# Group norm of the state-space passes: sums spread by TensorE, reciprocal of the full tile, gathered row ends

### What does this kernel compute?

```python
def causal_conv(xpad, conv_w, conv_b):              # xpad: 3 old rows, then the new ones
    out = conv_b
    for i in range(4):
        out = out + xpad[:, i:i + t] * conv_w[i]
    return jax.nn.silu(out)

xs, Bm, Cm = split(causal_conv(xbc_pad, conv_w, conv_b))
y, h = ssd_chunked(xs, Bm, Cm, dt, A)               # samples: ssd_recurrent, from the state h0
y = (y + d_skip * xs) * jax.nn.silu(z)
yg = y.reshape(b, t, 8, 256)                        # 8 groups
yg = yg * lax.rsqrt(jnp.mean(yg * yg, axis=-1, keepdims=True) + EPS)
m_o = yg.reshape(b, t, 2048) * ssm_norm_w
conv_prompt = xbc[:, -3:]                           # the raw tiles' last rows are outputs too
conv_sample = xbc_pad[:, -3:]
```

### What does the change do?

The sum of squares becomes two products of a 128x128 matrix of ones with the 128x260 halves of the squares, which leave the sum on every partition; `spread_norm` and the copy after it go from the passes. ScalarE takes the root of the full 128x520 tile, VectorE the reciprocal in two halves of 128x260 between the steps of the recurrence, and `norm` follows in the third step. GpSimd gathers the four raw tiles' last columns into one 128x44 tile, `tails`, which one product with the identity turns. The old rows are loaded as 96x128 and turned once. The stores of the convolution state become eight per pass, the loads four.

```diff
             def step_aux(g, prev):
-                pe.wait_ge(S("scl_in"), 48 * g + 48)
+                pe.wait_ge(S("scl_in"), 64 * g + 64)
                 pe.wait_ge(S("dense_read"), 6 * g + N_SSM + 4)
                 if prev:
                     pe.wait_ge(S("h_done"), 4 * g)
-                for i in range(4):
-                    mm = pe.transpose(ps[0:11, 5, i * P:(i + 1) * P], raw[:, i, SEQ:SEQ + 11], ident)
-                mm.then_inc(S("ctok_done"), 1)
-                for i in range(4):
-                    mm = pe.transpose(ps[:, 4, i * 24:(i + 1) * 24], scl[:, i * P:(i + 1) * P], ident[0:24, 0:24])
+                pe.wait_ge(S("dconv_steps"), 8 * g + 1)
+                pe.matmul(ps[0:44, 5, 0:P], tails[:], ident, start=True, stop=True).then_inc(S("ctok_done"), 1)
+                mm = pe.transpose(ps[:, 4, 0:96], scl, ident[0:96, 0:96])
...
             def step_norm(g):
                 pe.wait_ge(S("sqg_added"), g + 1)
-                sum_squares(pe, g + 1, sqg[:, 0, :])
+                for h in range(2):
+                    mm = pe.matmul(ps[:, 6 + h, 0:TH], ones, sqg[:, 0, h * TH:(h + 1) * TH], start=True, stop=True)
+                mm.then_inc(S("norm_summed"), 1)
...
                 D(1)
-                if prev:
-                    spread_norm(pe, g)
                 step_turn(g, prev)
...
+            def root_group(g):
+                act.wait_ge(S("norm_summed"), g + 1)
+                if not isinstance(g, int) or g > 1:
+                    act.wait_ge(S("ssm_ready"), 2 * g - 2)
+                act.activation(two(rbg), tile_out(3), ACT.Sqrt, scale=1.0 / 256,
+                               bias=eps[:, 0:1]).then_inc(S("norm_root"), 2)
...
-                act.activation(ctok[0:11, :], ps[0:11, 5, :], ACT.Copy).then_inc(S("ctok_ready"), 1)
+                act.activation(ctok, ps[0:44, 5, 0:P], ACT.Copy).then_inc(S("ctok_ready"), 1)
                 if prev:
-                    root_norm(act, g, 256)
+                    root_group(g)
...
+            def recip_half(g, h):
+                v.wait_ge(S("norm_root"), 2 * g + 2)
+                v.reciprocal(rbg[:, h * TH:(h + 1) * TH], rbg[:, h * TH:(h + 1) * TH]).then_inc(S("norm_recip"), 1)
...
             def group(g, prev, more):     # VectorE
...
-                if prev:
-                    norm(g - 1)
                 v.wait_ge(S("turned"), g + 1)
...
                 for c in range(4):
                     v.wait_ge(S("y_done"), 4 * g + c + 1)
...
                     if c < 2:
                         masked(g, c + 2)
+                        if prev:
+                            recip_half(g, c)
...
+                    if prev and c == 2:
+                        norm(g - 1)
...
             def group(i, prev):           # GpSimd
                 if prev:
                     add_squares(i - 1)
+                g.wait_ge(S("dense_read"), 6 * i + N_SSM + 4)
+                if prev:
+                    g.wait_ge(S("ctok_done"), i)
+                ends = raw[:, :, SEQ:SEQ + 11]
+                g.tensor_tensor(tails[:].rearrange("p (i t) -> p i t", t=11), ends,
+                                ones[:, 0:44].rearrange("p (i t) -> p i t", t=11), ALU.mult).then_inc(S("dconv_steps"), 1)
```

More of the change, by code:

```diff
@@ L111, in build @@
         eps = sb("eps", [P, 1])
+        tails = sb("tails", [P, 44])
         ps = ctx.enter_context(nc.psum_tensor("ps", [P, 8, 512], F32))
@@ L263, in build @@
         scl, ra = R(ra, 512)
-        scl = scl[0:24, :]
+        scl = scl[0:96, 0:P]
         smallg, sa = W(sa, 512)
         ctok, sa = W(sa, 512)
+        ctok = ctok[0:44, 0:P]
         assert sa <= keep and ra <= 3 * SLOT, (sa, ra)
@@ L523, in root_norm, with spread_no @@
                                bias=eps[0:rows, 0:1]).then_inc(S("norm_root"), 1)
+        def spread_no(e):
+            return e - NG if e else 0
         def recip_norm(v, e):
@@ L530, in copy_norm @@
         def copy_norm(act, e, out):
-            act.wait_ge(S("norm_spread"), e + 1)
+            act.wait_ge(S("norm_spread"), spread_no(e) + 1)
             act.activation(out[:, 0:SEQ], ps[:, 7, :], ACT.Copy).then_inc(S("norm_copied"), 1)
@@ L553, in rms_dve @@
             recip_norm(v, e)
-            v.wait_ge(S("norm_copied"), 2 * e + 2)
+            v.wait_ge(S("norm_copied"), 2 * spread_no(e) + 2)
             for k in range(KT):
@@ L641, in load_conv @@
                 src = state_conv[0].rearrange("b i c -> (b i) c")
-                for o, c, n in ((0, 256 * g, 256), (256, DI + P * g, P), (384, DI + NG * P + P * g, P)):
-                    sp.dma_start(scl[:, o:o + n], src[:, bass.ds(c, n)]).then_inc(S("scl_in"), 16)
+                for i, c in enumerate((256 * g, 256 * g + P, DI + P * g, DI + NG * P + P * g)):
+                    sp.dma_start(scl[24 * i:24 * i + 24, :], src[:, bass.ds(c, P)]).then_inc(S("scl_in"), 16)
             def store_state(g):
@@ L652, in store_conv @@
                 sp.wait_ge(S("ctok_ready"), g + 1)
-                for o, c, n in ((0, 256 * g, 256), (256, DI + P * g, P), (384, DI + NG * P + P * g, P)):
-                    sp.dma_start(conv_prompt[0, 0][:, bass.ds(c, n)], ctok[0:3, o:o + n]).then_inc(S("ctok_out"), 16)
-                    sp.dma_start(conv_sample[0, :, 2, :][:, bass.ds(c, n)], ctok[3:11, o:o + n]).then_inc(S("ctok_out"), 16)
+                for i, c in enumerate((256 * g, 256 * g + P, DI + P * g, DI + NG * P + P * g)):
+                    sp.dma_start(conv_prompt[0, 0][:, bass.ds(c, P)], ctok[11 * i:11 * i + 3, :]).then_inc(S("ctok_out"), 16)
+                    sp.dma_start(conv_sample[0, :, 2, :][:, bass.ds(c, P)],
+                                 ctok[11 * i + 3:11 * i + 11, :]).then_inc(S("ctok_out"), 16)
             def store_prompt_state(g):
@@ L775, in _ @@
             sp.wait_ge(S("stored"), 12 * 16)
-            sp.wait_ge(S("ctok_out"), 96 * NG)
+            sp.wait_ge(S("ctok_out"), 128 * NG)
             sp.wait_ge(S("state_out"), 32 * NG)
@@ L1025, in step_turn @@
                 if prev:
-                    pe.wait_ge(S("norm_copied"), 2 * g + 2)
+                    pe.wait_ge(S("norm_root"), 2 * g + 2)
                 for c in range(4):
@@ L1117, in _ @@
             sbr(0, 0, 8, 14)
-            spread_norm(pe, NG)
             pe.wait_ge(S("h_done"), 4 * NG)
@@ L1131, in _ @@
             sbr(2, 0)
-            pe.wait_ge(S("norm_copied"), 2 * NG + 2)
+            pe.wait_ge(S("norm_root"), 2 * NG + 2)
             pe.wait_ge(S("decode_read"), POS_READ)
@@ L1499, in group @@
                 if prev:
-                    act.wait_ge(S("ctok_out"), 96 * g)
-                act.activation(ctok[0:11, :], ps[0:11, 5, :], ACT.Copy).then_inc(S("ctok_ready"), 1)
+                    act.wait_ge(S("ctok_out"), 128 * g)
+                act.activation(ctok, ps[0:44, 5, 0:P], ACT.Copy).then_inc(S("ctok_ready"), 1)
                 if prev:
-                    root_norm(act, g, 256)
+                    root_group(g)
                     act.activation(anm[:, 0:1], eps[:, 0:1], ACT.Tanh)
@@ L1519, in group @@
                     gate_ahead(1)
-                if prev:
-                    copy_norm(act, g, rbg)
                 act.wait_ge(S("turned"), g + 1)
@@ L1558, in _ @@
             group(NG - 1, True, False)
-            root_norm(act, NG, 256)
-            copy_norm(act, NG, rbg)
+            root_group(NG)
             act.wait_ge(S("aux_done"), NG + 1)
@@ L1958, in masked @@
                                     ALU.mult).then_inc(S("M_ready"), 1)
+            def recip_half(g, h):
+                v.wait_ge(S("norm_root"), 2 * g + 2)
+                v.reciprocal(rbg[:, h * TH:(h + 1) * TH], rbg[:, h * TH:(h + 1) * TH]).then_inc(S("norm_recip"), 1)
             def norm(g):
-                v.wait_ge(S("norm_copied"), 2 * g + 4)
+                v.wait_ge(S("norm_recip"), 2 * g + 4)
                 for j in range(2):
@@ L1979, in group @@
                     for t in range(1, 4):
-                        if prev and pair and t == 2:
-                            recip_norm(v, g)
                         for i in (2 * pair, 2 * pair + 1):
@@ L2050, in group @@
                         masked(g, c + 2)
+                        if prev:
+                            recip_half(g, c)
                     if c == 0 and not more:
                         rank_keys()
+                    if prev and c == 2:
+                        norm(g - 1)
+                if prev:
+                    v.wait_ge(S("ssm_ready"), 2 * g)
                 for j in range(2):
@@ L2073, in _ @@
             rank_found()
-            recip_norm(v, NG)
+            recip_half(NG, 0)
+            recip_half(NG, 1)
             norm(NG - 1)
@@ L2269, in _ @@
                 if i == 0:
-                    v.wait_ge(S("norm_copied"), 2 * NORM2 + 2)
+                    v.wait_ge(S("norm_copied"), 2 * spread_no(NORM2) + 2)
                 v.wait_ge(S("c11_out"), q + 1)
@@ L2355, in group @@
```

(6 more changed lines are left out.)

### Where does the old version spend its time?

One profiled execution on the slowest core, in us unless ns is written; L12 is line 12 of the kernel. 1 busy time (PEld: TensorE's weight loads), 2 busy tenths in 40 slices (PEclk: granted clock), 3 DMA queues, 4 the chain that ended last, 5 costly groups with the idle time before them and its releaser, 6 DMA issues.

```text
span 1546.3 us, 20898 instructions
## 1 busy us (share of the span) xinstructions
PE 1497.3 (97%) x7581; PEld 1274.2 (82%) x7581; DVE 815.9 (53%) x1703; ACT 440.3 (28%) x979; POOL 122.4 (8%) x160
## 2 busy tenths in 40 slices
PE   6999898899999999999999999999999999999998
PEld 5787587788888888888888888888788888888887
DVE  3410887624777777778775100122766666664232
ACT  3121412624455555546634110000121011010001
POOL 1000111101001101101100610000000000010000
PEclk7999898999999999999999999999999999999999
DMA  7112012213553553462437423221222223302221
GB/s 226 38 31 83 14 50 79 89 57 93 158 151 101 141 163 97 141 175 74 139 118 249 138 89 101 82 78 59 82 82 82 82 82 93 98 21 76 75 75 56
DMA packets 159842, 151.43 MB, mean 98 GB/s; under 512 B 12138, under 2 KB 150922, under 8 KB 158234
## 3 DMA queue, kind: packets, MB, share of 16 engines
q1 hardware_dynamic: 152642, 134.28, 28.2%
q0 software_dynamic: 2816, 8.39, 1.9%
q10 hardware_dynamic: 4320, 7.87, 1.8%
HBM read 137.38 MB, written 13.37 MB: 97 GB/s over the span
## 4 chain that ended last, share of the span: by engine, by line
PE 90%; DVE 4%; DMA 2%; ACT 2%; issue 2%; DVEq 0%; SPq 0%; ACTq 0%; POOLq 0%; POOL 0%
PE ps L478 49%; PE ps L1207 24%; PE ps L1223 4%; PE ps L945 1%; PE ps L1056 1%; PE ps L1050 1%; DVE ssm_o L1837 1%; PE ps L828 1%; PE ps L795 1%; PE ps L506 1%; PE ps L1053 1%; PE ps L514 1%; PE ps L1299 1%; PE ps L956 1%; DMA ring<-in_w_ssm_br 1%
## 5 line engine op out<-in xcount | busy, mean ns | idle before, releaser
L478 PE MATMUL ps<-xn,ring 128*128 128x260 f32 (+1 forms) x2752 | 628.7, 386 | 5.8 <-ACT work L1364 1.9
L478 PEld LDWEIGHTS ps<-xn,ring 128*128 128x128 f32 (+1 forms) x2752 | 518.9, 191 | 88.7 <-issue 3.8
L478 PE MATMUL ps<-ssm_o,ring 128*128 128x260 f32 x512 | 114.6, 383 | 1.7 <-DMA ring<-in_w_ssm_br 1.7
L478 PEld LDWEIGHTS ps<-ssm_o,ring 128*128 128x128 f32 x512 | 96.4, 190 | 16.4 <-issue 2.1
L1207 PE MATMUL ps<-uT,ring 128*128 128x260 f32 x352 | 84.3, 382 | 0.0
L1984 DVE SCALAR_TENSOR_TENSOR work<-work 128x512 f32<-128x512 f32 x96 | 67.6, 768 | 25.3 <-ACT work L1492 25.3
L1207 PEld LDWEIGHTS ps<-uT,ring 128*128 128x128 f32 x352 | 66.9, 190 | 10.3
L1633 ACT ACTIVATE work<-ps 128x260 f32<-128x260 f32 x30 | 11.6, 388 | 175.9 <-PE ps L1207 175.9
L1628 ACT ACTIVATE work<-ps 128x260 f32<-128x260 f32 x30 | 11.6, 388 | 170.7 <-DVE xT L2231 87.8
L2208 DVE TENSOR_TENSOR work<-ps,work 128x260 f32<-128x260 f32 x30 | 12.9, 429 | 89.0 <-PE ps L1207 89.0
L478 PE MATMUL ps<-uT,ring 128*128 128x260 f32 x256 | 56.9, 383 | 0.4 <-DVE uT L2145 0.4
(11 more groups left out here) (436 smaller groups left out, 2286.0 us busy)
## 6 DMA issues: line engine op xcount, KB each, us to landing
ring<-in_w_in SPq DMA_DIRECT2D x34, 1024.0 KB, 5.3
ring<-in_w_ffn_gate SPq DMA_DIRECT2D x11, 1024.0 KB, 5.3
ring<-in_w_ffn_up SPq DMA_DIRECT2D x11, 1024.0 KB, 5.3
ring<-in_w_in SPq DMA_DIRECT2D x16, 512.0 KB, 8.3
work<-in_state_ssm SPq DMA_DIRECT2D x16, 512.0 KB, 8.2
work<-sample_rows SPq DMA_DIRECT2D x8, 1024.0 KB, 4.7
out<-work SPq DMA_DIRECT2D x16, 512.0 KB, 4.3
ring<-in_w_ssm_br SPq DMA_DIRECT2D x8, 1024.0 KB, 9.9
```

Source lines behind the costliest of these rows:

```text
L478: mm = pe.matmul(ps[0:m, 2 * pair + h, 0:TH], lhs[k], rhs[k][:, h * TH:(h + 1) * TH], start=(k == 0), stop=(k == len(lhs) - 1))
```

### How long did it take before?

| | before |
|---|---|
| time, median of 3 runs (lowest to highest) | 1549.6 us (1547.18 to 1550.02) |
| the profiled execution's own time | 1548.24 us |
| its span in the profile | 1546.3 us |
| TensorE (PE) busy | 1497.3 us, 97% |
| VectorE (DVE) busy | 815.9 us, 53% |
| ScalarE (ACT) busy | 440.3 us, 28% |
| GpSimd (POOL) busy | 122.4 us, 8% |
| chain that ended last, TensorE's share | 90% |
| mean granted TensorE clock | 0.986 |

### What was expected?

It took TensorE to bound the passes, busy 79.8 of every 80 us. Waits of 3.6 minus savings of 1.9 give 1.7 us per pass, 12 over seven; less 0.5 and 1.4 leaves plus 10: 1559 us, range 1551 to 1567.

### Faster or slower?

Run time went up by 1.4%.

The kernel became slower: 1569.32 us (median of 4 runs, 1566.96 to 1575.0) against 1549.48 us, a ratio of 1.0136 with a 95% interval of 1.0107 to 1.0166 (ratios here are taken over all runs, not from the two medians alone). The profiled execution took 1566.96 us, its span is 1564.8 us (before 1546.3), and the mean granted TensorE clock is 0.979 (before 0.986).

What follows compares the result with a forecast made beforehand.

Steps and rivals of the forecast that it cites:

- The wait itself: At `step_aux`, TensorE waits for `tails`, which GpSimd makes behind `add_squares`: about 3.3 us per pass.
- It would stand about 3.3 us in each of seven passes: TensorE reaches `step_aux` at 585.79, `tails` is ready near 589.1; only four contraction steps of `D(0)` cover it.
- the sum: Per pass 3.6 us of waits minus 1.9 saved; 12 over seven, less first-pass and last-spread savings: plus 10 us.
- the first pass's: Saving in the first pass: 0.5 us.
- What the change saves on TensorE: Per pass: spread 1.30 us, turns about 0.5, two 260-column products for ten short records 0.1; 1.9 us in all.
- turning the row ends as one tile and the old rows at once: Four row-end turns of 0.60 us become one product of about 0.25; merging old rows' turns saves perhaps 0.15.
- The reciprocal: On VectorE, 128x520 took 3.40 us, so each half is an estimated 1.7 us.
- the wait it makes: The reciprocal's second half, after the masking, delays the state needed at 580.67 to 581.0: about 0.3 us per pass.
- The case for the other side: Wait for `tails` does not bind, squares' chain ending some 3 us earlier: 7 times 1.6 us gained, 1537 us; faster 0.08.
- the 1.30 us of the spread: TensorE's spread of the norm, from 598.58 to the next turn at 599.88, leaves each pass: 1.30 us.

### Why was the prediction right on the direction and wrong on the size?

The main cause of the loss is a wait of TensorE for GpSimd, paid twice. The changed kernel puts the gather of the row ends on GpSimd behind the addition of the squares, which waits for the end of the pass before; TensorE stood for it 21.9 us in seven passes, and six of the seven times it then ran at the lower clock, which cost another 10.9 us. With the gather put ahead of that addition, and nothing else changed, the kernel took 1542.6 us instead of 1569.3; beside it the kernel before took 1546.8, so a loss of 1.4% became a gain of 0.3%.

- The wait itself: the prediction read 3.3 us per pass from the kernel before, as the distance from `step_aux` to the end of the addition and a small GpSimd product. It measured 3.0 to 3.2 us. This step was right, and so was the direction.
- What failed is the step "It would stand about 3.3 us in each of seven passes": it priced the wait at the time stood, and no term of the sum holds the clock behind it. The product that ended the wait and the work up to the sum of squares took 4.21 us at full clock and 5.60 to 7.20 us in six of the seven passes, at a mean granted clock of 0.57 to 0.73. With seven unused products run in the wait, the clock stayed at 1.00 there and the kernel took 1558.3 us, 11.5 more than the kernel before beside it, where the sum had added 10. So the clock is what carried the time out of the range of 1551 to 1567.
- That the rest of the sum came so near is partly luck. In the profile with the wait filled, the stretch from the first `step_aux` to the last lost 10.6 us, where the sum's terms come to 13 for it (seven waits, six passes' savings and the first pass's); and behind the last one, where the sum gives back 3 us, 1.1 us were lost.
- The passes of the kernel before showed nothing of this: TensorE never stood longer than 0.17 us in one of them, at full clock throughout. But ahead of the passes the trace before showed TensorE waits of 4.6 to 5.6 us, and two of the three slices of its page with a granted clock of 7 or 8 tenths hold them (lines below the list). That should have widened the range upwards.
- The Trainium skill, "TensorE: Matmul & The Clock Gate", section "HAM oscillation — how this bites in real kernels", describes a matmul kernel in which each wait for a transfer sends TensorE back to the slower of its two clocks, so that the next tile starts slow. This case agrees for six of the seven waits, which are for GpSimd and not for a transfer; after the first the clock stayed at 1.00.
- What the change saves on TensorE: the prediction said 1.9 us per pass. Taken at full clock, a pass took 56.8 us with the wait filled by products and 55.5 before; it holds 3.3 us more between the recurrence and `step_aux` and about 0.2 us from the reciprocal, so 2.2 us were saved. The size was close, but one part was luck: turning the row ends as one tile and the old rows at once was to save 0.35 and 0.15 us, and saved 0.03 and 0.42 (the last section has the runs).
- The reciprocal: half of 128x520 was estimated at 1.7 us and took 1.77; the wait it makes, forecast at 0.3 us per pass, was about 0.2, since the dense records ahead of the last `step_y` span 2.05 us from start to start instead of 1.84. In the last pass there were two waits, of 1.0 and 0.4 us, that the prediction does not have. Cutting both halves to 8 columns removed these two and left the wait for the gather at 21.9 us.
- The case for the other side, a gain of about 13 us (1537) if the wait did not bind, was too good: with the gather put ahead the gain was 4.2 us (1546.8 less 1542.6). With the wait gone, TensorE waits 1.07 us per pass for the last silu. That chain runs over ScalarE's Tanh, which waits for the sample convolution on GpSimd, and none of the removed work was on it. In the kernel before, TensorE spent that time on the 1.30 us of the spread. A pass then takes 54.65 us, 0.85 us less than before.

The waits of TensorE and the clock row on the page of the kernel before:

```profile
PE ps L506 <- DVE ssm_o L1694: 5.6, 1, 5.6
PE ps L854 <- DMA ssm_o<-in_x_prompt: 4.8, 1, 4.8
PE ps L795 <- ACT ssm_o L1390: 4.6, 1, 4.6
...
PEclk7999898999999999999999999999999999999999
```

The span grew by 18.5 us: from `step_aux` of the first pass to that of the last the changed kernel lost 20.0 us; ahead of the first it was 2.7 us earlier, where the change does nothing, and behind the last 1.2 us were lost. Why the part ahead differs was not tried; the six kernels of this case reach that point between 364.0 and 368.2 us.

### What carries over to other kernels?

Before work is moved to an idle engine, look at what stands in front of it in that engine's program: GpSimd was busy 8% of the span, but its next instruction waited for the end of another chain. Where TensorE is to stand some 3 us in every pass of a loop, as here, price the wait as the time stood plus the products at half clock that may follow it; here the second part was half as large as the first. And look at the next wait in line before counting what a removed instruction saves: it may have been covering that wait.

### What did the runs show of the hardware?

The granted clock did not follow every wait alike. After the first wait of the changed kernel, 3.03 us, it stayed at 1.00; after six others of 3.1 to 3.2 us it fell, once for longer than the rest (a mean of 0.57 over 7.20 us, against 0.71 to 0.73 over 5.6 to 5.9 us). With the gather ahead of the addition, waits of about 1.07 us in every pass left it at 1.00 from 420 to 744 us; yet in the last pass, after waits of 0.34 and 1.02 us close together, the mean from 790 to 800 us was 0.83. The changed kernel has nearly the same two waits in its last pass, 0.38 and 1.02 us, and stayed at 1.00 there. What sets these apart was not tried.

The gather that cost so much saved next to nothing. From the turn of the row ends to the sum of squares TensorE took 4.67 us before, 4.25 us with four transposes of the row ends and the old rows turned at once (no gather), and 4.22 us with the gathered tile, made ahead of the addition: 0.42 us came from the single turn of the old rows, and 0.03 us from the gather. The product of the tile holds TensorE 0.35 us until the next start, and the four transposes 0.44 us, where the prediction had taken a difference of 0.35 us.
